# A decoder trunk on eight cores: the order of the sample softmax, its transposes, the value loads and the feed-forward scalings

## The diff under test

The exponential of the sample softmax moves ahead of the reciprocals and squares of iteration 8 on ScalarE; its transposes move from iteration 8 to 9 on TensorE, behind the scores of that iteration. The value products begin in iteration 10 instead of 9, but 12 instead of 10 of them stand inside the attention. The queue has value 7 ahead of the second weight load and values 8 to 11, not only 8 and 9, ahead of the fourth. On VectorE blocks 0 and 1 are scaled inside iterations 12 to 15, four tiles in each.

```diff
 KEYS_AT = {it: (2 * it, 2 * it + 1) for it in range(8)}
-VALUES_AT = {9: (0, 1), 10: (2, 3), 11: (4, 5), 12: (6,), 13: (7,), 14: (8,), 15: (9,)}
+HFFN_AT = {12: ((0, range(0, 4)),), 13: ((0, range(4, 8)),), 14: ((1, range(0, 4)),), 15: ((1, range(4, 8)),)}
+VALUES_AT = {10: (0, 1, 2), 11: (3, 4), 12: (5, 6), 13: (7, 8), 14: (9, 10), 15: (11,)}
...
# TensorE, iteration
+                    if it == 9:
+                        s_turn("sP", Ps, S.at("Ps", 0))
                     s_keys(KEYS_AT.get(it, ()))
                     s_values(VALUES_AT.get(it, ()))
                     out(b, 2 * h)
                     if b + 1 < 4:
                         ssum(b + 1, h)
-                    if it == 8:
-                        s_turn("sP", Ps, S.at("Ps", 0))
                     out(b, 2 * h + 1)
...
# TensorE, first blocks of the feed-forward part
             up(0, 0, 0)
             take(("n3", 3), nring)
             sums(("n3", 3), sq2, NB, range(4))
-            s_values((10, 11))
+            s_values((12,))
             up(0, 0, 1)
-            s_values((12,))
+            s_values((13,))
             up(0, 1, 0)
-            s_values((13,))
+            s_values((14,))
             up(0, 1, 1)
-            s_values((14,))
             down(0, 0)
...
# ScalarE, iteration
                     if b + 1 < 4:
                         exps(b + 1, h)
+                    if it == 8:
+                        a.wait_ge(*S.at("nmx", 0))
+                        act(Es[:], psS[:, 0:256], AF.Exp, scale=1.0 / 16.0, bias=nmx[:], accum_out=sms[:]).then_inc(*S.inc("Es", 0))
                     if b + 1 < 4:
                         inverse(b + 1, h)
...
-                    if it == 8:
-                        a.wait_ge(*S.at("nmx", 0))
-                        act(Es[:], psS[:, 0:256], AF.Exp, scale=1.0 / 16.0, bias=nmx[:], accum_out=sms[:]).then_inc(*S.inc("Es", 0))
...
# VectorE, iteration
                     add_out(b, 2 * hh + 1)
-                    if b == 3:
-                        hffn(0, range(2 * hh, 2 * hh + 2))
-            hffn(1)
+                    for fb, of in HFFN_AT.get(it, ()):
+                        hffn(fb, of)
             hffn(2)
             hffn(3)
...
# GpSimd, the queue of loads
             g_.wait_ge(*S.at("kv_used", ("value", 2)))
+            kv_load("value", 7)
             ffn_load(0, 1)
-            kv_load("value", 7)
             g_.wait_ge(*S.at("kv_used", ("value", 4)))
             ffn_load(0, 2)
-            kv_load("value", 8)
-            kv_load("value", 9)
+            for s in range(8, 12):
+                kv_load("value", s)
             g_.wait_ge(*S.at("ps_full", ("out", 3, 7)))
             ffn_load(0, 3)
-            for s in range(10, NS):
+            for s in range(12, NS):
                 kv_load("value", s)
```

## The program it belongs to

```python
hm = _rmsnorm(x, norm_mem_g)
qm = einsum('btd,dc->btc', hm, w_qm).reshape(b, t, MEM_HEADS, MEM_HEAD_DIM)
s = einsum('bthd,bmhd->bhtm', qm, mem_k) * (MEM_HEAD_DIM ** -0.5)
p = softmax(s, axis=-1)
ctx = einsum('bhtm,bmhd->bthd', p, mem_v).reshape(b, t, D_MODEL)
x = x + einsum('btc,cd->btd', ctx, w_om)
hf = _rmsnorm(x, norm_ffn_g)
a = relu(einsum('btd,df->btf', hf, w_up))          # hidden 4096
x = x + einsum('btf,fd->btd', a * a, w_down)
```

## The kernel as it stood

| | before |
|---|---|
| time, median of 3 runs | 957.73 us (950.4 to 1077.98) |
| profiled execution, its own time | 950.09 us |
| its span, slowest core | 948.5 us |
| spans of the eight cores | 941.1 to 948.5 us |
| mean granted TensorE clock | 0.977 to 0.982 |
| TensorE matmul busy | 869.5 us, 92% |
| VectorE, ScalarE, GpSimd busy | 39%, 44%, 19% |
| chain that ended last | PE 81%, DVE 5%, DMA 5%, ACT 3%, issue 3%, POOL 1% |
| one value load / one feed-forward weight load, as written on the core | 512 KB / 1024 KB |

### One profiled run, no edit

How to read it: one execution, slowest core, us unless ns; L and a number is a source line. 1 busy time by engine, 2 the same in 40 slices (tenths; PEclk the granted TensorE clock), 3 DMA queues, 4 the chain that set the end, 5 groups by cost and what they waited for, 6 DMA issues and landing times.

```text
span 948.5 us, 16299 instructions; the slowest of 8 cores (941.1 to 948.5 us)
## 1 busy us (share of the span) xinstructions
PE 869.5 (92%) x5937; PEld 523.7 (55%) x5965; DVE 374.5 (39%) x687; ACT 415.9 (44%) x726; POOL 177.0 (19%) x244
## 2 busy tenths in 40 slices
PE   1877998998999899979889999999999999999995
PEld 0655886776675544434334556655656556655563
DVE  2555564565564654523732222122221122213345
ACT  2454555645484544434353333533434332345542
POOL 4471614545654111101000000000000000000000
PEclk9997999999999999989989999999999999999998
DMA  8996262402205989656572255220045000001123
GB/s 185 196 208 101 76 153 41 158 1 68 69 25 90 161 123 155 123 89 100 102 131 46 45 89 90 46 44 1 7 84 90 1 1 1 1 1 79 79 80 123
DMA packets 24814, 77.32 MB, mean 82 GB/s; under 512 B 4224, under 2 KB 8608, under 8 KB 21792
## 3 DMA queue, kind: packets, MB, share of 16 engines
q0 software_dynamic: 12816, 55.66, 33.5%
q1 hardware_dynamic: 11920, 20.61, 6.4%
HBM read 113.34 MB, written 13.34 MB: 134 GB/s over the span
## 4 chain that ended last, share of the span: by engine, by line
PE 81%; DVE 5%; DMA 5%; ACT 3%; issue 3%; POOL 1%; DVEq 0%; ACTq 0%; POOLq 0%
PE ps L359 77%; DMA Vb<-cv 3%; DMA xT<-xp 2%; DVE hT L1290 1%; ACT sq L881 1%; PE ps L581 1%; PE ps L838 1%; ACT ez L881 1%; POOL rst L1697 0%; PE ps L714 0%; PE ps L735 0%; ACT rst L881 0%; DVE hm L1290 0%; PE ps L386 0%; DVE cum L1310 0%
## 5 line engine op out<-in xcount | busy, mean ns | idle before, releaser
L359 PE MATMUL ps<-hfT,wup 128*128 128x452 bf16 (+1 forms) x1280 | 232.2, 342 | 2.4 <-DVE hfT L1290 2.4
L359 PE MATMUL ps<-a,wdn 128*128 128x452 bf16 (+1 forms) x1280 | 227.6, 337 | 0.0
L1628 DVE TENSOR_TENSOR xT<-ps,xT 128x452 f32<-128x452 f32 (+1 forms) x160 | 93.8, 587 | 289.7 <-PE ps L359 289.7
L359 PEld LDWEIGHTS ps<-hfT,wup 128*128 128x128 bf16 x1280 | 125.8, 99 | 104.6 <-issue 9.3
L359 PEld LDWEIGHTS ps<-a,wdn 128*128 128x128 bf16 x1280 | 123.9, 97 | 100.0 <-issue 0.2
L881 ACT ACTIVATE rr<-ps 128x452 f32<-128x452 f32 (+1 forms) x160 | 82.0, 513 | 216.9 <-PE ps L359 216.5
L881 ACT ACTIVATE a<-rr 128x452 bf16<-128x452 f32 (+1 forms) x160 | 87.5, 547 | 14.9 <-ACT rr L881 0.4
L359 PE MATMUL ps<-ex,B 128*128 128x512 bf16 x246 | 60.3, 387 | 3.1 <-DVE ex L1514 1.8
L359 PE MATMUL ps<-hm,A 128*128 128x512 bf16 x254 | 58.2, 382 | 2.3 <-DVE hm L1290 2.3
L881 ACT ACTIVATE sq<-xT 128x1024 bf16<-128x1024 f32 (+1 forms) x38 | 45.2, 1226 | 18.7 <-DVE xT L1521 8.9
L1521 DVE TENSOR_TENSOR xT<-ps,xT 128x512 f32<-128x512 f32 x32 | 22.1, 690 | 71.2 <-PE ps L359 71.1
(11 more groups left out here) (223 smaller groups left out, 1017.2 us busy)
## 6 DMA issues: line engine op xcount, KB each, us to landing
Kb<-ck POOLq DMA_DIRECT2D x16, 512.0 KB, 11.3
Vb<-cv POOLq DMA_DIRECT2D x16, 512.0 KB, 8.7
wup<-w_up POOLq DMA_DIRECT2D x8, 1024.0 KB, 11.2
wdn<-w_down POOLq DMA_DIRECT2D x8, 1024.0 KB, 11.1
y_p<-yH SPq DMA_DIRECT2D x8, 904.0 KB, 3.6
xT<-xp POOLq DMA_DIRECT2D x4, 1024.0 KB, 24.6
xT<-xp SPq DMA_DIRECT2D x4, 1024.0 KB, 9.6
wout<-w_out POOLq DMA_DIRECT2D x1, 2048.0 KB, 48.5
```

The costliest lines, as they stand in the source:

```text
L359: i = e.matmul(out, lhsT=lhs[k], rhs=rhs[k], start=k == 0, stop=k == len(lhs) - 1)
L1628: e.tensor_tensor(out=xv, in0=ps[:, 0:n_], in1=xv, op=ALU.add).then_inc(*S.inc("ps_out_dve", ("dn", p_, b, ct)))
```

## A guess before measuring

TensorE, busy 92% of the span, was taken to set the time, so only its gaps could be won. About 10 us won less 5 us back left some 5 us, giving 949 us, range 939 to 960.

## Timing with the edit

The kernel needs nearly the same time, 0.42% less.

| | before | after |
|---|---|---|
| time, median of 20 runs | 955.49 us | 951.59 us |
| ratio to before, 95% interval | | 0.9958 (0.9945 to 0.9972) |
| span of the profiled execution | 948.5 us | 951.0 us |

The change is worth about 4.0 us (0.42% of 955.5). The two profiled spans stand the other way round: cores 4 to 7 ran the changed kernel at a lower granted clock than cores 0 to 3 (0.973 against 0.980) and lost 4 us outside the changed stretch as well (821.9 us on the mean against 817.9).

A forecast was written before the change was run, and what follows sets the result against it.

The forecast's parts named there:

- 10 us won: Two TensorE waits, for sample probabilities and scaled rows, go: together 7 us, and perhaps 1.5 us more of clock after each.
- 5 us returned: Late values 8, 10 and 12 behind weight loads in the queue take back 5 us in all, clock included.
- The wait for the sample probabilities: TensorE's 4.68 us wait before the sample transposes goes, with perhaps 1.5 us more of clock after it.
- The wait for the scaled rows of block 0: TensorE's 2.37 us wait goes, since block 0 is scaled by iteration 13, with perhaps 1.5 us more of clock.
- Value 8 lands some 4 us late: Value 8, wanted an iteration earlier but behind two weight loads, lands some 4 us after TensorE asks.
- Value 10 lands some 2 us late: By the same queue arithmetic, value 10 lands some 2 us after TensorE asks for it.
- Value 12 costs about what value 11 did: Value 12, behind the weights that wait for the last attention output, costs about value 11's earlier wait, 2.54 us.
- A longer row of value waits: Successive value waits each lower TensorE's clock, costing 15 us instead of 5, for 962 us; no chance of its own given.

## Review

### Why the prediction was right in its outcome, and which of its steps missed

The measured gain of 4.0 us has one main cause: the sample exponential runs ahead of a reciprocal and two squares on ScalarE. With that move alone the kernel took 0.9929 of its time before, 6.8 us less. The new places of the value products and loads hand part of that back. The load of values for sample token 8 ("value 8") is asked for sooner and stands behind weight loads: TensorE waits 4.5 us for it on the mean core (the mean over the eight cores) and then runs its matmuls at half clock for a while. The scalings, when only they were spread over iterations 12 to 15, gave nothing.

The forecast was a gain of some 5 us, to 949 us, made of 10 us won and 5 us returned. The kernel took 951.59 us, ratio 0.9958 against before. Point by point:

- **The wait for the sample probabilities goes and takes some clock with it, about 6 us together.** Right in mechanism, slightly too small. The whole wait of 4.69 us is gone in the changed kernel. With the exponential alone it fell to 1.11 us, and the matmuls right behind it became 2.5 us faster, where the forecast had put 1.5 us of clock. The granted clock on core 2 was 0.77 from 415 to 425 us and is 1.00 with the exponential moved; 16 score matmuls there had taken 4.22 us, and take 3.62 us.
- **The wait for the scaled rows of block 0 goes and gives its 2.4 us and some clock, nearly 4 us.** This step failed. The wait went and the 32 matmuls behind it got 1.5 us faster, but with only the scalings spread the kernel took 1.000 of its time before (0.9991 to 1.0009). The last attention output releases a weight load, and the next values stand behind it, so that they land a nearly fixed time after that output: on the mean core TensorE started on value 11 some 16.3 us after that weight load was issued in the kernel before, and 16.9 us after it with the scalings spread, having waited for it both times. The wait for the rows ran beside that load, and what TensorE saved there it waited again at values 10 and 11: 6.7 us on the mean core instead of 1.9. Added to the early exponential, the scalings again changed nothing (0.9928 against 0.9929).
- **Value 8 lands some 4 us late, since it is asked for an iteration sooner and still stands behind weight loads.** Right as to the wait: 4.47 us on the mean core, 5.12 us on the slowest. The slow matmuls behind it cost some 2 us more, for which the forecast had no room: its own waits, 4 and 2 us, already come to more than the 5 us taken back. With the third weight load issued behind value 11 instead of ahead of value 8, that wait fell to 0.25 us, the matmuls up to the first feed-forward products, waits taken off, from 57.8 to 55.8 us, and the ratio from 0.9958 to 0.9920. By the Trainium skill, page "DMA: Bandwidth & Descriptors", section "Two DMAs through the same engine are not ordered", descriptors within one queue of one DMA engine start in order. By that rule a value starts only behind the weights issued before it; the fall of the wait when the order was changed agrees.
- **Value 10 lands some 2 us late.** It did not: one core of eight waited 1.3 us for it. The wait for value 8 had already given its load the time. Once that wait was taken away by moving the weight load, value 10 was 2.2 us late.
- **Value 12 costs about what value 11 did.** Too small: 3.2 us on the mean core against 1.8 us. TensorE comes to it sooner, as the rows no longer hold it up, and it stands right behind the weight load that the last attention output releases; this is where part of the step that failed came back. With value 12 issued ahead of that load, the wait was 0 and the ratio 0.9897.
- **A longer row of value waits could lower the clock and make it slower.** The two value waits do cost clock: 15 matmuls behind value 8 took 5.06 us and 3.63 us a little later, and 32 behind value 12 took 8.62 us and the next 32 took 6.28 us. They took the place of clock losses behind the waits that went, and the matmuls of the stretch took 2.0 us less in all. The 962 us named for this case do not follow from its sum either: with 15 us returned instead of 5, the 949 us become 959.

So the sum came out near partly by luck. The forecast was 6 us from the probabilities, 4 us from the scaled rows and 5 us back. The early exponential alone gave 6.8 us, the scalings nothing, and the other moves, by the ratios 0.9928 without them and 0.9958 with them, took back some 3 us. The nearly 4 us that were counted for a wait hidden beside a load met 2 us too much taken back and the first wait sized too low.

### What to carry to other kernels

Before counting a wait as won, look for what runs beside it: a load that is released by an earlier event and asked for a little later takes the time back, as the values behind the fourth weight load did: a wait of 2.4 us was removed and the time stayed at 1.000. Where one queue carries small loads that are soon needed and large ones that are needed late, its order is part of the schedule: moving one 1 MB load behind four of 512 KB, or one 512 KB load ahead of one of 1 MB, shortened the stretch from the last sample keys to the end of the sample values by 4.4 us each on the mean core (4.0 and 2.8 us on cores 0 to 3). And asking for the same data in fewer, larger steps can shorten the time between the use that frees a buffer and the use of its refill: from the issue of value 8 to the moment when TensorE stood at it, 14.5 us became 6.1.

### What the runs showed of the hardware that was not expected

The same wait does not always cost the same clock. With only the sample exponential moved, TensorE waited 2.37 us for the scaled rows, and the 32 matmuls after it took 7.95 us on core 0 and 6.27 us on core 7 of the same execution. First the product row and the window of core 0, then those of core 7 (windows: us, busy and count of PE, PEld, DVE, ACT and POOL, granted clock, DMA share, GB/s):

```profile
461.08 7.95 PE L359 MATMUL ps<-hfT,wup 128*128 128x452 bf16 x32 [2.37 <-DVE hfT L1290]
...
460.00:470.00 10.00, 8.76 (x35) 3.94 (x36) 10.00 (x16) 5.71 (x10) 1.36 (x3) 0.83 0.85 131
```

```profile
462.90 6.27 PE L359 MATMUL ps<-hfT,wup 128*128 128x452 bf16 x32 [2.37 <-DVE hfT L1290]
...
460.00:470.00 10.00, 7.63 (x39) 3.48 (x37) 9.37 (x15) 5.98 (x10) 2.11 (x4) 1.00 0.68 107
```

Core 7 kept 1.00, that is 2.4 GHz, and core 0 had a mean of 0.83, between 2.4 and 1.2 GHz. In windows of 1 us core 0 shows 0.50 from 462 to 464 us and 1.00 from 465 us on, so part of the 32 matmuls ran at half clock. By the Trainium skill, page "TensorE: Matmul & The Clock Gate", section "Part 1: The HAM clock gate", the gate lets through either all of the clock or half of it, so a mean between them is a share of time at each; these windows agree. What made the two cores differ stays open. Such a wait is therefore worth its length plus 0 to 1.7 us here (7.95 less 6.27), and the means over eight cores are the safer reading.
